# One encoder layer on eight cores: the recurrence's squares, taps and copies in another order, the memory keys and values prepared inside the attention, and the first head prepared over all PSUM banks

## The chip, the cores and the metric

The kernel runs on the 8 NeuronCores of one Trainium2 chip, one program on all of them with different data. The metric is the device time of the slowest core in microseconds (us). A core has TensorE (PE, matrix products into the eight banks of PSUM), VectorE (DVE), ScalarE (ACT), GpSimd (POOL) and SyncE (SP); each runs its own instructions strictly in order, and they wait for each other on semaphores. DMA transfers are issued from SP and from POOL.

## The reference

One layer for x of 2 x 8192 x 1024. The parts that this change touches:

```
h = rms_norm(x);  proj = h @ w_in          # 512 recurrence | 512 gate | 256 q latent | 128 kv latent | 32 rope key
for both directions:                        # RG-LRU, 512 channels
    xf = depthwise_conv(proj[:, :512], width 4)
    r, i = sigmoid(block_diag(xf, w_a)), sigmoid(block_diag(xf, w_i))
    a = exp(-8 r softplus(-lam));  b = sqrt(1 - a^2) * i * xf
    h_t = a_t h_(t-1) + b_t                 # scan over the sequence
# latent attention, 8 heads, 8192 keys
q, k, v from RMS-normalised latents;  q, k = rms_norm over 96 (64 + 32 rope);  rope on 32
o = softmax(q k^T / sqrt(96)) v
x = x + concat(norm(lru), norm(o)) @ w_out
# memory: 256 tokens, 4 heads of 128
mem_n = rms_norm(mem);  k, v = mem_n @ w_mem_kv;  k = rms_norm(k)
x = x + softmax(q k^T / sqrt(128)) v @ w_mem_o
x = x + convffn(x)
```

## The kernel before

Each core owns 2048 positions of one of the two sequences (CH = 2048) and sees the other three quarters too, since it computes all keys and the whole recurrence itself. The program is written by hand per engine, and the order of the work is the order of the code.

**Recurrence stage** (`pe_stage_a`, `act_stage_a`, `dve_stage_a`, `pool_stage_a`). A loop over `A_ITERS`, i from -5 to 24. Two things run through it, staggered: 21 blocks of the input projection, k (16 blocks of 512 positions for keys and recurrence, 4 for gate and q latent, one for two halo positions), and 22 windows of the recurrence, i (12 of 512 positions, then 5 forward and 5 backward of 409 or 410). Pass i does window i, the taps of window i+1, block k = i+2 and the first two units of block i+3. In one pass

- ACT squares block i+3 (L1186), does 8 tanh (L1196, L1206), 8 exponentials (L1226, L1228), 4 roots (L1232), and Ln and Exp for the norms (L1258, L1261);
- PE multiplies the gates (L878), projects six units of eight matmuls (L863), sums squares with ones (L905);
- DVE evacuates the units (L1503, L1505, L1511), turns the rope key (copies of the rope tables into TABK at L1513 and L1514, product at L1516), adds the convolution's taps 2, 1, 0 of one channel tile after another, each on the result of the last (L1538), does (i+1)x (L1610), the product with the root (L1646), the scan (L1652) and copies the state (L1655);
- POOL computes tap 3 (L791), casts the finished convolution for the gates (L797), and then issues the load of block i+4 (L804). X3 has two buffers.

Every fourth pass DVE also makes rope angles (L1681 to L1695) with two sines on ACT. All four engines end the stage together (`end_of_stage`: drain and a common semaphore).

**Memory stage.** mem is loaded row-wise (L666), normalised, transposed on PE (L646), multiplied with w_mem_kv (L837, L845); K is normalised (L1135 to L1141, L1429). A second `end_of_stage`.

**Attention stage.** First the q weights' rotated columns (L1702), copies of the key's rope part (L1707, L1708), rope tables of the own positions on 32 partitions in five blocks (L1440 to L1453), then head 0 is prepared by the same steps that later run beside another head (`side_plan`): for each of 16 key blocks k (PE L955, DVE copy L1744 and square L1746), v (PE L970, DVE L1755), kss (PE L963, DVE L1750), all through PSUM banks 6 and 7; rk (Ln and Exp on ACT, L1307, L1309); for five query blocks q, qss, qn (DVE L1760 to L1778, ACT L1152, L1154); then the scores of two halo positions (hq, hs, hx, hp, ho). Then `attention_steps`: for each of 8 heads 2 x 64 tiles, each with 2 matmuls for scores (L939), one exponential over 1024 columns (L1303) and 2 matmuls for values (L949), and beside them at fixed tile numbers the side steps of the next head. After 64 tiles the accumulators are copied out (L1730) and divided (L1734).

**Rest.** Output projection, memory cross-attention and ConvFFN; the change leaves their code as it is, but for where buffers lie.

## Time and profile before

| | |
|---|---|
| three runs | 2889.82 us median, 2886.83 to 2891.96 |
| the profiled execution | 2890.2 us, its slowest core (core 4) spans 2888.5 us |
| cores | 2879.6 to 2888.5 us, granted clock 0.876 to 0.879 |
| busy | PE 2128.0, DVE 1707.1, ACT 1979.0, POOL 262.9 us |

The span is what lies between the first and the last instruction of a core; busy is the sum of an engine's instructions. Below, a time that ends in decimals like 124.35 is a point counted from the span's start.

### The profile page before, as it was taken

The numbers are of one execution on the slowest core, as the hardware profiler recorded it, in microseconds if no ns is written. First come the engines' busy times: TensorE is split into PE (matmuls) and PEld (weight loads), VectorE is DVE, ScalarE is ACT, GpSimd is POOL, SyncE is SP. The second block draws the span as 40 slices with busy tenths as digits, with TensorE's granted clock in tenths as the row PEclk, the third lists the DMA queues.
The fourth block names the chain that finished last, engine by engine and source line by source line (L and its number), as shares of the span: only waits on it lengthen the run. The fifth ranks groups of instructions, "written<-read, shape, count | busy, mean of one in ns | idle before, by whom it ended". The sixth has DMA issues, their size and how long they took to land.

```text
span 2888.5 us, 39744 instructions; the slowest of 8 cores (2879.6 to 2888.5 us)
## 1 busy us (share of the span) xinstructions
PE 2128.0 (74%) x11350; PEld 920.8 (32%) x11350; DVE 1707.1 (59%) x2928; ACT 1979.0 (69%) x2404; POOL 262.9 (9%) x309
## 2 busy tenths in 40 slices
PE   4444444463113989898989898989967969999985
PEld 1111111121011434343433333333324434555542
DVE  3577878899745444444444434442135649988975
ACT  4666666688521889898989898989954645444430
POOL 1222222233110000000000000000010001110100
PEclk9777777885555999999999999999989989999998
DMA  7221212230030000000000000013010205332306
GB/s 143 30 33 29 37 30 33 31 47 1 14 74 1 1 1 1 1 1 1 1 1 1 1 1 1 1 30 77 1 47 1 21 10 56 41 45 26 41 8 117
DMA packets 98335, 74.87 MB, mean 26 GB/s; under 512 B 56624, under 2 KB 89680, under 8 KB 98128
## 3 DMA queue, kind: packets, MB, share of 16 engines
q0 software_dynamic: 81936, 46.54, 12.4%
q1 hardware_dynamic: 16192, 25.78, 3.6%
q8 instruction: 104, 1.70, 0.2%
q14 instruction: 103, 0.84, 0.1%
HBM read 110.45 MB, written 8.39 MB: 41 GB/s over the span
## 4 chain that ended last, share of the span: by engine, by line
PE 44%; DVE 19%; ACT 17%; issue 12%; DMA 5%; DVEq 1%; POOL 1%; ACTq 0%; SPq 0%; POOLq 0%
ACT arena L1303 12%; PE psum L939 12%; PE psum L949 10%; PE psum L1095 7%; DVE arena L1538 4%; PE psum L1109 4%; DMA arena<-xt 3%; PE psum L863 2%; DVE arena L1876 2%; DVE arena L1652 2%; PE psum L1046 1%; DMA arena<-posk 1%; PE psum L1027 1%; PE psum L1029 1%; PE psum L878 1%
## 5 line engine op out<-in xcount | busy, mean ns | idle before, releaser
L1303 ACT ACTIVATE arena<-psum,arena 128x1024 bf16<-128x1024 f32 x1024 | 1064.3, 1111 | 75.9 <-PE psum L939 64.3
L939 PE MATMUL psum<-arena 128*128 128x512 bf16 x2048 | 615.4, 382 | 41.7 <-ACT arena L1303 38.8
L949 PE MATMUL psum<-arena 128*128 128x512 bf16 x2048 | 618.7, 384 | 34.9 <-DVE arena L1730 34.3
L1095 PE MATMUL psum<-arena 128*128 128x412 bf16 (+1 forms) x1760 | 323.9, 337 | 5.1 <-DVE arena L1876 1.8
L1401 ACT ACTIVATE arena<-psum,arena 128x410 f32<-128x410 f32 (+1 forms) x220 | 149.7, 692 | 258.8 <-PE psum L1095 218.9
L878 PE MATMUL psum<-arena 128*128 128x512 bf16 (+2 forms) x176 | 64.4, 478 | 339.5 <-ACT arena L1206 324.2
L1876 DVE SCALAR_TENSOR_TENSOR arena<-psum,arena 128x410 f32<-128x410 f32 (+1 forms) x440 | 274.8, 643 | 45.6 <-ACT arena L1401 21.2
L939 PEld LDWEIGHTS psum<-arena 128*128 128x128 bf16 x2048 | 163.4, 97 | 393.2 <-issue 313.7
L863 PE MATMUL psum<-arena 128*128 128x512 bf16 (+1 forms) x1008 | 250.0, 401 | 33.8 <-DVE arena L1503 13.2
L949 PEld LDWEIGHTS psum<-arena 128*128 128x128 bf16 x2048 | 168.2, 97 | 170.9 <-issue 47.4
L1095 PEld LDWEIGHTS psum<-arena 128*128 128x128 bf16 x1760 | 168.6, 97 | 147.8 <-issue 15.9
L1538 DVE SCALAR_TENSOR_TENSOR arena<-arena 128x512 f32<-128x512 f32 (+2 forms) x264 | 191.6, 728 | 25.5 <-DVE arena L1516 3.5
L1109 PE MATMUL psum<-arena 128*128 128x410 bf16 (+1 forms) x880 | 173.7, 338 | 13.3 <-DVE arena L1892 13.1
L863 PEld LDWEIGHTS psum<-arena 128*128 128x128 bf16 x1008 | 100.4, 106 | 185.0 <-issue 99.9
L1730 DVE COPY arena<-psum 128x512 f32<-128x512 f32 x32 | 20.7, 688 | 223.6 <-PE psum L949 221.7
L1186 ACT ACTIVATE arena<-arena 128x4096 bf16<-128x4096 bf16 x16 | 57.8, 3615 | 131.6 <-DMA arena<-xt 131.6
L1744 DVE CAST arena<-psum 64x512 bf16<-64x512 f32 x128 | 87.4, 683 | 95.7 <-PE psum L955 95.4
L878 PEld LDWEIGHTS psum<-arena 128*128 128x128 bf16 x176 | 14.3, 101 | 379.5 <-issue 371.2
L1768 DVE TENSOR_TENSOR arena<-arena 128x410 f32<-128x410 f32 x40 | 23.6, 589 | 167.6 <-ACT arena L1154 167.6
L791 POOL TENSOR_SCALAR arena<-arena 128x512 f32<-128x512 f32 (+2 forms) x88 | 89.4, 1024 | 262.6 <-DVE arena L1610 262.6
L1734 DVE RECIPROCAL arena<-arena 64x256 f32<-64x256 f32 x64 | 110.6, 1740 | 2.7 <-DVE arena L1778 1.2
L1109 PEld LDWEIGHTS psum<-arena 128*128 128x128 bf16 x880 | 82.8, 98 | 91.8 <-issue 32.8
(217 smaller groups left out, 2752.2 us busy)
## 6 DMA issues: line engine op xcount, KB each, us to landing
arena<-xt POOLq DMA_DIRECT2D x20, 1024.0 KB, 8.9
arena<-w_up POOLq DMA_DIRECT2D x44, 256.0 KB, 5.7
arena<-xt SPq DMA_DIRECT2D x4, 1640.0 KB, 9.0
out<-arena SPq DMA_DIRECT2D x16, 410.0 KB, 15.9
arena<-w_down POOLq DMA_DIRECT2D x22, 256.0 KB, 11.1
arena<-w_in SPq DMA_DIRECT2D x1, 3072.0 KB, 33.3
arena<-w_in SPq DMA_DIRECT2D x1, 2048.0 KB, 14.8
arena<-w_mem_kv POOLq DMA_DIRECT2D x1, 2048.0 KB, 20.2
```

The costliest lines, as they stand in the source:

```text
L791: pool.tensor_scalar(out=XC3[:, ct, 0:n], in0=tap_src(w, ct, 3), scalar1=PP[:, cwo + ct * 4 + 3:cwo + ct * 4 + 4], scalar2=ppc("cb", 4 * k ...
L863: ins = pe.matmul(ps[g % 2][:, 0:n], lhsT=w3[:, kc, u * 128:(u + 1) * 128], rhs=x_of(k)[:, kc, :], start=(kc == 0), stop=(kc == 7))
L878: pe.matmul(ps[4 + 2 * (ct % 2) + gate][:, 0:n], lhsT=WGL4[k % 2][:, ct, gate, :], rhs=XCB3[:, ct, 0:n], start=True, stop=True).then_inc(g ...
L939: ins = pe.matmul(ps[2 * (i % 2) + half], lhsT=kt[:, t * 128:(t + 1) * 128], rhs=qt[:, q0 + 512 * half:q0 + 512 * (half + 1)], start=True, ...
L949: ins = pe.matmul(ps[4 + half], lhsT=vv3[:, t, :], rhs=PT[i % 4][:, 512 * half:512 * (half + 1)], start=(t == 0), stop=(t == NKT - 1))
L1095: ins = pe.matmul(ps[g % 5][:, 0:n + 2], lhsT=WUP4[j % 4][:, kc, s, :], rhs=HNT3[:, kc, t0:t0 + n + 2], start=(kc == 0), stop=(kc == 7))
L1109: ins = pe.matmul(ps[5 + gd % 3][:, 0:n], lhsT=WDN[r % 2][jj][:, k * 128:(k + 1) * 128], rhs=ACTT[r % 2][jj][:, q0:q0 + n], start=(jj == 0 ...
L1303: act.activation(out=PT[i % 4], in_=psum[:, b:b + 1024], func=AF.Exp, scale=RK[h % 2][:, i % NKT:i % NKT + 1]).then_inc(ex.s, ex.tick(i))
L1401: act.activation(out=c_[:, 0:n], in_=ps[(2 * it + s) % 5][:, 1:n + 1], func=AF.Identity, scale=PP[:, fwo + 3 * chn + 1:fwo + 3 * chn + 2], ...
L1538: ins = dve.scalar_tensor_tensor(out=out, in0=tap_src(w, ct, tp), scalar=cw, in1=out, op0=ALU.mult, op1=ALU.add)
L1734: dve.reciprocal(out=RB[0:64, c], in_=OC[64:128, c]).then_inc(o_rec.s, o_rec.tick(Q, step[3]))
L1876: dve.scalar_tensor_tensor(out=c_[:, 0:n], in0=ps[g % 5][:, tp:tp + n], scalar=PP[:, fwo + 3 * chn + tp:fwo + 3 * chn + tp + 1], in1=c_[:, ...
```

## The change

In the recurrence stage ACT squares block i+3 after the roots of pass i instead of at its beginning; POOL issues the load of block i+4 after the third cast instead of after the fourth; the taps of four channel tiles are staggered, so that a tap no longer follows the tap it builds on; the two copies into TABK and the scaling of the second weight block WY3 go to POOL (the latter from ACT), the forward state is saved per channel tile, and the second weight block is loaded only when the first has landed. The own positions' rope tables are made at the stage's end on 128 partitions; the sum of squares of the key's rope part is made once for all heads there (KRSS), and so are the loads of the attention's weights.

The memory stage and its `end_of_stage` go. Memory is loaded transposed, and its norm, keys and values become side steps of head 2 (which run beside head 1's tiles): mss, mtw, four times mk, mks, mkn, and four times mv, with roots as `pow` on POOL. w_mem_kv is loaded in two halves into one buffer.

Head 0 is prepared by a list of its own (`prologue_steps`) over banks 0 to 5 and 7, with key squares and value copies on ACT, and q, qss, qn spread between the key blocks. Its halo product (hp, ho) moves to tiles 3 to 12 of its own attention. For every head the key root is a `pow` on POOL over 128x64 instead of Ln and Exp on ACT.

```
+            for j in range(16):                       # side_plan, h == 1
+                at.setdefault(3 + j // 2, []).append(("hp", 0, j))
+            at.setdefault(12, []).append(("ho", 0)); t = 13
...
+            if h == 2:
+                put(4, "mss")
+                put(7, "mtw")
+                for j in range(4):
+                    put(10 + 8 * j, "mk", j)
+                    put(12 + 8 * j, "mks", j)
+                    put(15 + 8 * j, "mkn", j)
+                for j in range(4):
+                    put(46 + 3 * j, "mv", j)
...
+        def prologue_steps():
+            order = [nqb - 1] + list(range(nqb - 1))
+            for kb in range(NKB):
+                yield ("k", 0, kb)
+                yield ("v", 0, kb)
+                if kb:
+                    yield ("kss", 0, kb - 1)
+                if kb // 3 < nqb:
+                    yield (("q", "qss", "qn")[kb % 3], 0, order[kb // 3])
+            yield ("kss", 0, NKB - 1)
+            yield ("rk", 0)
+            yield ("hq", 0)
...
+            def root(buf, n, done, *key):             # POOL
+                pool.tensor_tensor(out=buf, in0=buf, in1=NEGH[:, 0:1].to_broadcast([128, n]), op=ALU.pow)
...
+                elif what == "mkn":                   # POOL, then DVE
+                    pool.wait_ge(side.s, side.at("mks", 2, step[2]))
+                    root(MKR, MEM, mk_rb, step[2])
...
+                if i == -2:                           # pool_stage_a
+                    pool.wait_ge(wy_in.s, wy_in.at("w"))
+                    for kc in range(8):
+                        ins = pool.tensor_scalar(out=WY3[:, kc, :], in0=STGY3[:, kc, :], scalar1=ppc("gat", kc), scalar2=None, op0=ALU.mult)
...
+                    pool.tensor_copy(out=TABK[64:96], in_=FC[32 * j:32 * j + 32]).then_inc(krc.s, krc.tick(k))
+                    pool.tensor_copy(out=TABK[96:128], in_=FS[32 * j:32 * j + 32]).then_inc(krt.s, krt.tick(k))
...
+                        if ct == 2:
+                            x_block(i + 4)
...
-                for ct in range(4):                   # dve_stage_a
-                    if 0 <= k < KB:
+                for ct in range(6):
+                    if 0 <= k < KB and ct < 4:
                         evac(k, 2 + ct)
...
-                        taps(w, ct)
+                        for tp, c in ((2, ct), (1, ct - 1), (0, ct - 2)):
+                            if 0 <= c < 4:
+                                tap(w, c, tp)
+                if i == NL:
+                    own_angles(dve)
...
+                if i > -3:                            # act_stage_a, behind the roots
+                    squares(i + 3)
```

**The pass of the recurrence.** On ACT, in the first pass and up to the second one's first tanh. Before (L1186 is the square of a block, L1196 the first tanh, L1232 the roots):

```order
L1186 ACTIVATE arena<-arena 128x4096
L1196 ACTIVATE arena<-psum,arena 128x512
L1206 ACTIVATE arena<-psum,arena 128x512
...
L1228 ACTIVATE arena<-arena 128x512
L1232 ACTIVATE arena<-arena 128x512 x4
L1258 ACTIVATE arena<-psum,arena 128x512
L1261 ACTIVATE arena<-arena 128x512
```

and now (L1258 the square, L1278 the first tanh, L1313 the roots, L1341 and L1344 Ln and Exp):

```order
L1278 ACTIVATE arena<-psum,arena 128x512
L1287 ACTIVATE arena<-psum,arena 128x512
...
L1309 ACTIVATE arena<-arena 128x512
L1313 ACTIVATE arena<-arena 128x512 x4
L1258 ACTIVATE arena<-arena 128x4096
L1341 ACTIVATE arena<-psum,arena 128x512
L1344 ACTIVATE arena<-arena 128x512
```

The square has moved from before the tanh to behind the roots. DVE in the same pass before, from (i+1)x to the root's product:

```order
L1610 SCALAR_TENSOR_TENSOR arena<-arena 128x512 x4
L1503 TENSOR_TENSOR arena<-psum,arena 128x512
L1538 SCALAR_TENSOR_TENSOR arena<-arena 128x512 x3
L1503 TENSOR_TENSOR arena<-psum,arena 128x512
L1538 SCALAR_TENSOR_TENSOR arena<-arena 128x512 x3
L1505 TENSOR_TENSOR arena<-psum,arena 128x512
L1538 SCALAR_TENSOR_TENSOR arena<-arena 128x512 x3
L1511 TENSOR_TENSOR arena<-psum,arena 64x512
L1513 COPY arena<-arena 32x512
L1514 COPY arena<-arena 32x512
L1516 TENSOR_TENSOR arena<-arena 64x512
L1538 SCALAR_TENSOR_TENSOR arena<-arena 128x512 x3
```

and now (L1677 is (i+1)x, L1577 to L1585 the evacuations, L1606 the taps):

```order
L1677 SCALAR_TENSOR_TENSOR arena<-arena 128x512 x4
L1577 TENSOR_TENSOR arena<-psum,arena 128x512
L1606 SCALAR_TENSOR_TENSOR arena<-arena 128x512
L1577 TENSOR_TENSOR arena<-psum,arena 128x512
L1606 SCALAR_TENSOR_TENSOR arena<-arena 128x512 x2
L1579 TENSOR_TENSOR arena<-psum,arena 128x512
L1606 SCALAR_TENSOR_TENSOR arena<-arena 128x512 x3
L1585 TENSOR_TENSOR arena<-psum,arena 64x512
L1588 TENSOR_TENSOR arena<-arena 64x512
L1606 SCALAR_TENSOR_TENSOR arena<-arena 128x512 x6
```

Still twelve taps, but now one, two, three and six of them behind the four evacuations; the two copies are gone.

**Head 0.** DVE before, one key block, repeated 16 times ahead of the five query blocks:

```order
L1744 CAST arena<-psum 64x512
L1746 TENSOR_TENSOR arena<-arena 64x512
L1755 CAST arena<-psum 128x4x64
L1750 TENSOR_SCALAR arena<-psum 128x4
```

and now, three key blocks with one query block, repeated five times (L1846 is the key block's copy, L1807 and L1809 are q, L1816 to L1826 qn):

```order
L1846 CAST arena<-psum 64x512 [waits s_side,s_bk_mm]
L1807 COPY arena<-psum 128x410 [waits s_bq_mm]
L1809 TENSOR_TENSOR arena<-arena 96x410 [waits s_side]
L1846 CAST arena<-psum 64x512 [waits s_bk_mm] x2
L1816 TENSOR_TENSOR arena<-arena 128x410 [waits s_bq_rb]
L1818 TENSOR_SCALAR arena<-arena 64x410 [waits s_bq_w]
L1819 TENSOR_TENSOR arena<-arena 32x410
L1820 TENSOR_TENSOR arena<-arena 32x410
L1823 TENSOR_TENSOR arena<-arena 32x410 [waits s_bq_w]
L1826 COPY arena<-arena 32x410 [waits s_bq_w]
```

Squares, value copies and the per-block sums have left DVE.

**Memory beside head 1's tiles.** DVE now (L1905 is mss, L1910 mtw, L1916 and L1918 mk, L1922 mks, L1927 mkn; L1883 to L1895 are the keys and values of head 2, L1873 is head 1's division); before, only the rows from L1883 on stood here:

```order
L1905 TENSOR_SCALAR arena<-psum 128x256
L1883 CAST arena<-psum 64x512
L1885 TENSOR_TENSOR arena<-arena 64x512
L1895 CAST arena<-psum 128x4x64
L1910 SCALAR_TENSOR_TENSOR arena<-arena 128x256 x8
L1890 TENSOR_TENSOR arena<-psum,arena 128x4
...
L1916 COPY arena<-psum 128x256
L1918 TENSOR_TENSOR arena<-arena 128x256
L1890 TENSOR_TENSOR arena<-psum,arena 128x4
L1922 TENSOR_SCALAR arena<-psum 128x256
...
L1927 SCALAR_TENSOR_TENSOR arena<-arena 128x256
```

L1910 and L1927 each wait for a root on POOL over 256 columns, and what follows them on DVE waits with them.

## Rows read from the trace of the kernel before

**Rows 1.** Windows: length; PE, PEld, DVE, ACT, POOL busy; clock; DMA share, GB/s.
```profile
0.00:124.35 124.35, 53.73 (x206) 21.20 (x206) 59.59 (x111) 59.79 (x76) 22.94 (x40) 0.87 0.55 99
124.35:553.40 429.05, 202.36 (x780) 77.54 (x780) 329.42 (x497) 296.54 (x371) 94.57 (x113) 0.74 0.21 32
553.40:774.35 220.95, 91.00 (x376) 33.38 (x376) 196.07 (x286) 176.90 (x272) 65.04 (x74) 0.68 0.11 17
946.74:2122.67 1175.93, 1086.17 (x6101) 428.21 (x6099) 467.57 (x868) 1100.19 (x1115) 3.15 (x4) 0.98 0.04 7
```

**Rows 2.** Timeline of one recurrence pass, ACT and POOL: start, duration, instruction, idle before it.
```profile
199.50 3.62 ACT L1186 ACTIVATE arena<-arena 128x4096 bf16<-128x4096 bf16 x1 [12.55 <-DMA arena<-xt]
226.88 0.94 POOL L804 DMA_DIRECT2D arena<-xt  x1
235.11 3.62 ACT L1186 ACTIVATE arena<-arena 128x4096 bf16<-128x4096 bf16 x1 [11.27 <-DMA arena<-xt]
```

**Rows 3.** Waits of DVE, 124.35 to 553.4: us in total, times, longest.
```profile
DVE arena L1610 <- ACT arena L1206: 59.2, 29, 7.0
DVE arena L1503 <- PE psum L863: 12.2, 11, 1.6
```

**Rows 4.** Timeline of DVE and PE in the same pass.
```profile
205.80 0.69 DVE L1610 SCALAR_TENSOR_TENSOR arena<-arena 128x512 f32<-128x512 f32 x1 [7.04 <-ACT arena L1206]
207.91 4.43 PE L863 MATMUL psum<-arena 128*128 128x512 bf16 x12
211.57 0.69 DVE L1503 TENSOR_TENSOR arena<-psum,arena 128x512 f32<-128x512 f32 x1 [1.59 <-PE psum L863]
212.18 2.47 DVE L1538 SCALAR_TENSOR_TENSOR arena<-arena 128x512 f32<-128x512 f32 x3
214.57 0.69 DVE L1503 TENSOR_TENSOR arena<-psum,arena 128x512 f32<-128x512 f32 x1
221.93 0.42 DVE L1514 COPY arena<-arena 32x512 f32<-32x512 f32 x1
```

**Rows 5.** Timeline of the start.
```profile
43.04 6.70 ACT L1178 ACTIVATE arena<-arena 128x768 bf16<-128x768 f32 x8
55.79 0.88 POOL L804 DMA_DIRECT2D arena<-xt  x1 [47.72 <-PE psum L863]
56.70 3.81 POOL L791 TENSOR_SCALAR arena<-arena 128x512 f32<-128x512 f32 x4
58.06 1.07 DVE L1516 TENSOR_TENSOR arena<-arena 64x512 bf16<-64x512 f32 x1
95.62 0.69 DVE L1610 SCALAR_TENSOR_TENSOR arena<-arena 128x512 f32<-128x512 f32 x1 [15.84 <-ACT arena L1206]
```

**Rows 6.** The page's DMA issues: KB each, median us to landing.
```profile
arena<-w_in SPq DMA_DIRECT2D x1, 3072.0 KB, 33.3
```

**Rows 7.** Timeline between the recurrence's end and the first exponential at 946.74.
```profile
786.41 0.20 ACT L1261 ACTIVATE arena<-arena 128x2 f32<-128x2 f32 x1
864.79 0.68 DVE L1744 CAST arena<-psum 64x512 bf16<-64x512 f32 x1 [0.17 <-DVE arena L1719]
910.21 0.59 DVE L1768 TENSOR_TENSOR arena<-arena 128x410 f32<-128x410 f32 x1 [2.09 <-ACT arena L1154]
913.30 0.26 DVE L1778 COPY arena<-arena 32x410 bf16<-32x410 bf16 x1
```

**Rows 8.** Exponentials beside head 1's steps, PE's wait in the attention, and a memory matmul.
```profile
1030.34 1.11 ACT L1303 ACTIVATE arena<-psum,arena 128x1024 bf16<-128x1024 f32 x1 [5.79 <-PE psum L939]
PE psum L949 <- DVE arena L1730: 34.3, 7, 5.2
1077.42 15.18 ACT L1303 ACTIVATE arena<-psum,arena 128x1024 bf16<-128x1024 f32 x15
813.31 1.05 PE L837 MATMUL psum<-arena 128*128 128x256 bf16 x8
```

**Rows 9.** The only power on POOL: durations in ns, shortest, median, longest.
```profile
L640 POOL TENSOR_TENSOR arena<-arena x2: 548/559/570, 797.2 to 801.3; 128x1 f32<-128x1 f32 x2
```

697 lines of the change are left out of this document (401 added, 296 removed).

## The prediction, made before the changed kernel ran

> **What bounds the kernel now.** I read the windows by stage first [rows 1]: start 124.35 us, twelve recurrence passes of 512 columns 429.05 us (35.8 each), nine of 410 columns 220.95 us, then to the first exponential 172.39 us (946.74 − 774.35), attention 1175.93 us, the rest 765.8 us, which the change leaves alone. In the twelve passes no engine is full: DVE 329.4 of 429, ACT 296.5, PE 202.4. The timeline of a pass says why [rows 2]: POOL issues the load of a block at 226.88, behind its last cast, and ACT, whose next instruction is that block's square, starts it at 235.11 after 11.27 us of idling; the tanh stand behind it. So the pass is a ring: load, square, tanh, DVE, cast, load. DVE feels it as waits for tanh, 59.2 us [rows 3]. The nine later passes have no square of this kind, and DVE is busy 196 of 221 us. Between 786.4 and 946.7 lie the memory stage, the rope tables and head 0, all short chains through two banks [rows 7]. In the attention ACT (1100) and PE (1086 of 1176) are both nearly full [rows 1], but seven times PE waits for DVE's copy of the accumulators, 34.3 us in all, and ACT for PE, 5.8 us the first time [rows 8].
>
> **The change, part by part.** The sum is made against the span of 2888.5 us; the execution took 2890.2, the median of the three runs is 2889.8.
>
> *Start, −21.* Before, the first key-rope product ends at 59.1, and the first (i+1)x is at 95.62, of which DVE waited 15.84 for the square behind the fourth load [rows 5]. The new weight scaling on POOL is limited by the second weight block, which landed 33.3 us after an issue at 2.6 [rows 6], about 36; I leave it there, since it is now issued later but with less beside it. ACT took 0.84 us for one of the eight pieces; POOL took about 1.0 for 512 columns of a two-step op [rows 5], so up to 1.5 for 768: 12 us, done at 48, the two copies 49, the product 50, against 59. The third block's load then goes out at 49 (before 55.8), lands in about 11 (8.2 in steady state [rows 2], slower here), and after it come square 3.6, its sums 3.4, two units 6.8, gates 1.0, table and two tanh 2.6: 77, against 95.6. DVE's own path would be ready at 69. That gives 18.6, and 2.4 more in that pass by the items below.
>
> *Twelve passes, −84.* The square now stands behind the roots, where its block was loaded a pass earlier: the load's wait is gone, and DVE becomes the limit. From 429 I take all of DVE's larger waits (79 us, of which [rows 3] has 71): 350. Two copies a pass leave DVE, 0.42 each and a gap [rows 4]: 12 x 0.95 = 11. The taps: three last 2.47 together, and what follows starts 2.39 after them (212.18 to 214.57) [rows 4]; with 0.75 for the last one alone, a tap that waits for its forerunner comes 0.86 after it ((2.47 − 0.75)/2), one that doesn't 0.67 (2.39 − 1.72). Eight of the twelve wait: 0.37 for each of 48 triples, 18. That leaves 321. New waits: the evacuations now come sooner one after another, after one tap or two, while a unit of eight matmuls takes 3.0 to 3.4 us where PE has just been idle (twelve in 4.43 [rows 4]). I add 2.0 a pass, 24 us: 345. The bounds are 321 (no wait) and 372 (every unit at the lower level, 31 us a pass). POOL's copies and the earlier load cost nothing: POOL was busy 95 of 429. ACT's pass is 24 us, below 28.
>
> *Nine short passes, −9.* Eight have taps, 1.5 each, less 3 for PE.
>
> *The stage's end, +8.* DVE gets ten operations on 514 columns for the own angles (5.5), the rotated weights, and ten small ones for the tables (4) behind two sines. What covered them, DVE's idling for the last norms, is about 3 us.
>
> *To the first exponential, −100.* Before, 160.3 from the end at 786.4. The memory stage, the tables and their DMA waits go wholly. Head 0: before, 16 key blocks and one query block ran from 864.8 to 913.6 [rows 7], four more query blocks and the halo followed, one chain after another. Now three key blocks and a query run together, limited by DVE: three copies 2.0, q 1.3, the tail of qn 3.35 (910.21 to 913.56) [rows 7], the wait for ACT between the third copy and qn (square 0.6, value copy 0.4, Ln, Exp: 2.3), PE 1.3: 10.3, five times 51.5. The last block, the key root on POOL, the halo scores and their exponential: 7, and a start of 1. Together 60; bounds 45 (DVE's work alone) and 75.
>
> *Attention, +13.* ACT loses Ln and Exp of the key root, 0.6 in seven heads: −4. The step qn no longer stands before the accumulators' copy in the first two heads' tiles, because their plans are shifted by 9 and 13 tiles: two of the seven stalls go, −13. PE gets nine pieces of eight matmuls at 0.9 to 1.05 [rows 8] and small ones, in tiles where it has no slack; each tile has its own 1.0 us anyway: +6.5. Then the roots. L1910 and L1927 wait for POOL's power over 256 columns, and behind them on DVE are the evacuations that PE waits for. A power over one column took 0.56 us [rows 9]; how much of that is per column no row tells. From below 2 ns (a two-step op, 1.0 us for 512 [rows 5]), from above 560 ns. I take the geometric middle, 34 ns: 8.7 us for 256 columns. The plan leaves three tiles, about 3.6 us. mtw: 5 late and eight products of 0.45; mkn: 4 late, four times. Together 24. With nothing per column it would be 5, the cost of the products.
>
> The Trainium skill (GPSIMD Engine Reference, § 3.1 Elementwise — side-by-side cycle accounting) counts about 12 cycles per element for code with data-dependent branches, against 1 to 3 for straight loops. By 12 cycles at its 1.2 GHz a power over 256 columns is an estimated 2.6 us, the roots would hide, and the sum would come out some 19 us lower; no row here shows a wide power. The same page (§ 4.1 Engine selection) advises against elementwise work there, "~2× slower for 2-input ops". That speaks against the scaling and the roots moving, not against the copies.
>
> Sum: −21 −84 −9 +8 −100 +13 = −193, so a span of 2695.5 and a time of 2697.
>
> **The rivals.**
> *PE paces the pass.* At the lower clock four units of 3.4 us come one after another, and DVE ends a pass after 2.8 + 13.6 + 1.5 + 4.2 + 2.9 + 4.9 = 30 to 31 us. Against it: a denser pass idles PE less. For it: the clock is 0.74 in this window [rows 1], between its two levels 1.2 and 2.4 GHz, in alternation. Twelve times 2.5: 2727.
> *The roots are slow.* At 100 ns a column a root takes 25.6 us; five times 22 late instead of the 24 counted, and 4 more in head 0: 2697 + 90 = 2787.
> *Slower than before, by the same instruction but for its whole duration.* If the per-column cost is c, the attention stalls by 5 x (256c − 3.6) and head 0 by 64c. The rest of the change gives 217; it is used up at c = 0.175 us. At 0.25 us the time is 2890 − 217 + 318 = 2991. [rows 9] allows it; a fixed cost that large for one column is the reason to doubt it.
> *Better.* The power costs little, and PE keeps the higher level in denser passes: −19 and −24: 2654.
> *The change doesn't do what it says:* the ring could stay if the load were still late. It is issued one cast earlier but needed some 20 us later, so I give it nothing.
>
> **How the numbers follow.** Main case 0.55 (2665 to 2730), PE paces 0.15, slow roots 0.12, better 0.13, slower 0.03, and 0.02 for something near no change. The range that leaves no more than two in ten outside is 2640 to 2755. A change within 0.2% (6 us) can't be told from none by this kernel's runs. Faster 0.96, same 0.01, slower 0.03.
>
> **What would show it.** A pass period of 28 to 29 us in the recurrence, ACT's square without a DMA wait, DVE 90% busy; the first (i+1)x at 77; the recurrence's last state copy near 660; the first exponential some 80 us after it; five stalls of PE for the accumulators' copy instead of seven; POOL's five wide powers at about 9 us each, and DVE waiting for them. The prediction is wrong if the passes stay above 31 us, if head 0 takes over 75, or if a wide power takes more than 25 us.

## The result, and the profile after

The changed kernel takes 2940.68 us (median of four runs, 2934.2 to 2946.51) where the kernel before takes 2888.65 (2886.83 to 2891.96): ratio 1.0178, 95% interval 1.0149 to 1.0208. It is slower by 1.8%. Predicted were 2697, with a range of 2640 to 2755. Some executions of any of these kernels run some per cent longer, with a lower granted clock on part of the cores; all times and ratios here leave them out. The profiled execution took 2934.2 us, its slowest core (core 2) spans 2932.5, against 2888.5 before.

The windows by stage, core 2, columns as in [rows 1]: the start up to the first state copy, twelve passes of 512 columns, nine of 410, and the attention from its first exponential to its last.

```profile
0.00:115.40 115.40, 57.09 (x202) 21.99 (x206) 57.00 (x108) 55.06 (x70) 46.16 (x55) 0.88 0.59 108
115.40:477.50 362.10, 220.38 (x765) 83.41 (x780) 327.65 (x473) 295.80 (x369) 131.43 (x137) 0.78 0.25 38
477.50:689.30 211.80, 91.96 (x434) 35.29 (x440) 192.47 (x284) 176.91 (x272) 92.66 (x92) 0.65 0.16 22
774.50:2166.20 1391.70, 1092.89 (x6114) 445.92 (x6237) 487.66 (x901) 1099.35 (x1102) 286.99 (x18) 0.91 0.04 8
```

Beside [rows 1]:

| stage | before | predicted | after |
|---|---|---|---|
| start | 124.4 | 103.4 | 115.4 |
| twelve passes | 429.1 | 345.1 | 362.1 |
| nine passes | 221.0 | 212.0 | 211.8 |
| to the first exponential | 172.4 | 80.4 | 85.2 |
| attention | 1174.9 | 1187.9 | 1391.7 |
| rest | 766.9 | 766.9 | 766.3 |

(Attention and rest are cut at the start of the last exponential, 2121.6 before.) Up to the first exponential the change gains 172.2 us, and the attention loses 216.8. The waits of core 2 between 960 and 1250, beside head 1's tiles, say where (us in total, times, longest):

```profile
ACT arena L1408 <- PE psum L1020: 213.0, 22, 41.1
PE psum L1053 <- DVE arena L1890: 189.4, 5, 40.1
DVE arena L1927 <- POOL arena L709: 152.7, 4, 39.0
...
DVE arena L1910 <- POOL arena L709: 39.2, 1, 39.2
```

Read it from below: DVE's mtw (L1910) and mkn (L1927) wait for POOL's root (L709) 39.2 and 152.7 us; PE's product for the values (L1053) waits 189.4 us for DVE's step kss (L1890), which stands behind them; ACT's exponentials (L1408) wait 213.0 us for PE. POOL's roots by shape, from the groups between 700 and 2200 (busy us, mean ns, idle before):

```profile
L709 POOL TENSOR_TENSOR arena<-arena 128x256 f32<-128x256 f32 x5 | 205.6, 41116 | 110.8 <-DVE arena L1905 76.5 <-DVE arena L1922 34.3
L709 POOL TENSOR_TENSOR arena<-arena 128x64 f32<-128x64 f32 x8 | 84.3, 10536 | 830.0 <-DVE arena L1890 786.8 <-DVE arena L1854 43.2
```

A root over 256 columns takes 41.1 us; the prediction had 8.7. One of the five in the timeline: the root starts, PE, ACT and DVE come to a stop within five microseconds, and all start again when it ends.

```profile
1033.83 41.12 POOL L709 TENSOR_TENSOR arena<-arena 128x256 f32<-128x256 f32 x1 [7.55 <-DVE arena L1922]
...
1038.20 2.20 ACT L1408 ACTIVATE arena<-psum,arena 128x1024 bf16<-128x1024 f32 x2 [1.10 <-PE psum L1020]
1038.53 0.59 PE L1020 MATMUL psum<-arena 128*128 128x512 bf16 x2
1075.05 0.48 DVE L1927 SCALAR_TENSOR_TENSOR arena<-arena 128x256 bf16<-128x256 f32 x1 [38.47 <-POOL arena L709]
1075.71 0.16 DVE L1890 TENSOR_TENSOR arena<-psum,arena 128x4 f32<-128x4 f32 x1 [0.17 <-DVE arena L1927]
...
1076.02 0.37 PE L1053 MATMUL psum<-arena 128*128 128x64 bf16 x4 [36.89 <-DVE arena L1890]
...
1078.25 1.12 ACT L1408 ACTIVATE arena<-psum,arena 128x1024 bf16<-128x1024 f32 x1 [37.85 <-PE psum L1020]
```

At the start, what answers to [rows 5] and [rows 6]: POOL's scaling of the second weight block (L789) begins at 45.79, behind its landing, and takes 17.49 us; the third block's load (L780) goes out behind it at 65.38, and ACT's square waits 19.94 us for it.

```profile
45.79 17.49 POOL L789 TENSOR_SCALAR arena<-arena 128x768 bf16<-128x768 f32 x8 [37.93 <-DMA arena<-w_in]
...
65.38 0.95 POOL L780 DMA_DIRECT2D arena<-xt  x1 [0.61 <-POOL arena L806]
...
75.98 3.62 ACT L1258 ACTIVATE arena<-arena 128x4096 bf16<-128x4096 bf16 x1 [19.94 <-DMA arena<-xt]
...
88.11 0.69 DVE L1677 SCALAR_TENSOR_TENSOR arena<-arena 128x512 f32<-128x512 f32 x1 [1.70 <-ACT arena L1287]
```

In the twelve passes ACT no longer waits for the load at all, and DVE waits 3.6 us for tanh, where it waited 59.2 [rows 3]:

```profile
DVE arena L1677 <- ACT arena L1287: 3.6, 7, 0.8
```

But DVE is as busy as before, 327.65 us against 329.4, though it has two copies less a pass. The groups of DVE in these passes (first the kernel before, then after) show the product with the root, L1646 before and L1723 after, and the evacuations:

```profile
L1646 DVE TENSOR_TENSOR arena<-arena 128x512 f32<-128x512 f32 x44 | 29.9, 739 | 1.2 <-DVE arena L1695 0.7 <-DVE arena L1478 0.5
```

```profile
L1723 DVE TENSOR_TENSOR arena<-arena 128x512 f32<-128x512 f32 x44 | 39.5, 959 | 1.2 <-DVE arena L1801 0.7 <-DVE arena L1550 0.5
L1577 DVE TENSOR_TENSOR arena<-psum,arena 128x512 f32<-128x512 f32 x48 | 32.1, 689 | 15.8 <-PE psum L881 15.2
```

The same instruction takes 959 ns instead of 739. One by one, the 11 of the 44 with no POOL operation beside them take 0.685 us, the 9 beside both table copies (L804, L806) 1.09, and the 18 beside a cast (L831) 1.01 to 1.10. The evacuations, which read one operand from PSUM, take 0.69 whatever POOL does.

### The profile page after: what moved, and what is told of

Same layout as the page of the kernel before. It is cut to its first block, busy times and chain, and to the rows that moved or that the text cites. A ratio compares the mean times of both kernels' runs of the same rounds, so it can differ in the third digit from the quotient of the medians.

```text
span 2932.5 us, 39722 instructions; the slowest of 8 cores (2920.9 to 2932.5 us)
## 1 busy us (share of the span) xinstructions
PE 2145.4 (73%) x11270; PEld 942.3 (32%) x11422; DVE 1679.2 (57%) x2844; ACT 1974.1 (67%) x2386; POOL 641.4 (22%) x376
## 4 chain that ended last, share of the span: by engine, by line
PE 44%; DVE 17%; ACT 14%; issue 12%; POOL 8%; DMA 2%; DVEq 1%; ACTq 0%; SPq 0%; POOLq 0%
PE psum L1020 12%; PE psum L1032 11%; ACT arena L1408 9%; POOL arena L709 7%; PE psum L1198 7%; PE psum L1212 4%; DVE arena L1729 3%; PE psum L881 2%; DVE arena L1606 2%; DVE arena L2023 2%; DMA arena<-w_in 1%; PE psum L1149 1%; PE psum L896 1%; PE psum L1130 1%; PE psum L1132 1%
## 5 line engine op out<-in xcount | busy, mean ns | idle before, releaser
L1408 ACT ACTIVATE arena<-psum,arena 128x1024 bf16<-128x1024 f32 x1024 | 1066.7, 1112 | 289.1 <-PE psum L1020 274.7
L1020 PE MATMUL psum<-arena 128*128 128x512 bf16 x1996 | 607.8, 384 | 54.4 <-ACT arena L1408 48.5
L1032 PE MATMUL psum<-arena 128*128 128x512 bf16 x1977 | 605.8, 386 | 30.8 <-DVE arena L1869 24.9
L709 POOL TENSOR_TENSOR arena<-arena 128x64 f32<-128x64 f32 (+1 forms) x13 | 289.9, 22297 | 940.8 <-DVE arena L1890 786.8
L1020 PEld LDWEIGHTS psum<-arena 128*128 128x128 bf16 x2048 | 167.1, 98 | 396.0 <-issue 313.9
L881 PE MATMUL psum<-arena 128*128 128x512 bf16 (+1 forms) x989 | 246.4, 405 | 19.8 <-DVE arena L1577 12.3
L1032 PEld LDWEIGHTS psum<-arena 128*128 128x128 bf16 x2048 | 166.9, 98 | 158.2 <-issue 37.0
L1198 PEld LDWEIGHTS psum<-arena 128*128 128x128 bf16 x1760 | 169.1, 97 | 147.4 <-issue 15.8
L1606 DVE SCALAR_TENSOR_TENSOR arena<-arena 128x512 f32<-128x512 f32 (+2 forms) x264 | 181.4, 744 | 4.6 <-DVE arena L1588 2.6
L1053 PE MATMUL psum<-arena 128*128 128x64 bf16 x448 | 31.6, 193 | 189.8 <-DVE arena L1890 189.4
L881 PEld LDWEIGHTS psum<-arena 128*128 128x128 bf16 x1008 | 104.3, 107 | 167.6 <-issue 78.4
L757 POOL DMA_DIRECT2D arena<-w_up x44 | 38.7, 889 | 472.9 <-PE psum L1198 378.2
L923 PE MATMUL psum<-arena 128*128 128x512 bf16 (+1 forms) x133 | 54.2, 576 | 114.3 <-ACT arena L1258 110.6
L825 POOL TENSOR_SCALAR arena<-arena 128x512 f32<-128x512 f32 (+2 forms) x88 | 96.0, 1100 | 157.9 <-DVE arena L1677 157.6
L1883 DVE CAST arena<-psum 64x512 bf16<-64x512 f32 x112 | 76.2, 681 | 87.4 <-PE psum L1038 87.3
L831 POOL CAST arena<-arena 128x512 bf16<-128x512 f32 (+2 forms) x88 | 82.9, 947 | 172.3 <-DVE arena L1606 171.1
## 6 DMA issues: line engine op xcount, KB each, us to landing
arena<-w_in SPq DMA_DIRECT2D x1, 3072.0 KB, 22.4
arena<-w_in SPq DMA_DIRECT2D x1, 2048.0 KB, 14.3
```

The lines of the kernel that those rows point to most:

```text
L709: pool.tensor_tensor(out=buf, in0=buf, in1=NEGH[:, 0:1].to_broadcast([128, n]), op=ALU.pow).then_inc(done.s, done.tick(*key))
L825: pool.tensor_scalar(out=XC3[:, ct, 0:n], in0=tap_src(w, ct, 3), scalar1=PP[:, cwo + ct * 4 + 3:cwo + ct * 4 + 4], scalar2=ppc("cb", 4 * k ...
L881: ins = pe.matmul(ps[g % 2][:, 0:n], lhsT=w3[:, kc, u * 128:(u + 1) * 128], rhs=x_of(k)[:, kc, :], start=(kc == 0), stop=(kc == 7))
L1020: ins = pe.matmul(ps[2 * (i % 2) + half], lhsT=kt[:, t * 128:(t + 1) * 128], rhs=qt[:, q0 + 512 * half:q0 + 512 * (half + 1)], start=True, ...
L1032: ins = pe.matmul(ps[4 + half], lhsT=vv3[:, t, :], rhs=PT[i % 4][:, 512 * half:512 * (half + 1)], start=(t == 0), stop=(t == NKT - 1))
L1198: ins = pe.matmul(ps[g % 5][:, 0:n + 2], lhsT=WUP4[j % 4][:, kc, s, :], rhs=HNT3[:, kc, t0:t0 + n + 2], start=(kc == 0), stop=(kc == 7))
```

## The experiments

All edits are of the changed kernel or of the run named. Times are those of the profiled execution; ratios to the kernel before have their 95% interval. Stages are cut as above, on each run's slowest core. The time of a head is from its first exponential to the next head's. A median is that of a run's executions, or, where eight cores are named, of the cores of the profiled one.

| run | us | ratio | twelve passes | first exponential | attention |
|---|---|---|---|---|---|
| changed kernel | 2934.2 | 1.0178 (1.0149 to 1.0208) | 362.1 | 774.5 | 1391.7 |
| memory roots on ScalarE | 2749.7 | 0.9506 (0.9491 to 0.9521) | 362.4 | 781.0 | 1197.0 |
| all roots on ScalarE | 2743.7 | 0.9489 (0.9473 to 0.9504) | 362.2 | 774.9 | 1196.0 |
| roots spread, on GpSimd | 2746.8 | 0.9493 (0.9472 to 0.9513) | 362.4 | 777.4 | 1197.3 |
| new start order | 2733.9 | 0.9449 (0.9434 to 0.9464) | 365.1 | 766.2 | 1195.8 |
| ring | 2806.8 | 0.9695 (0.9676 to 0.9715) | 413.9 | 835.3 | 1199.4 |
| taps in a row | 2751.3 | 0.951 (0.9496 to 0.9524) | 365.3 | 779.9 | 1198.7 |
| shared scaling | 2725.8 | 0.9416 (0.9402 to 0.943) | 360.5 | 755.8 | 1196.0 |
| copies behind taps | 2715.8 | 0.9404 (0.9388 to 0.942) | 357.4 | 750.1 | 1195.2 |
| copies on DVE | 2725.2 | 0.9433 (0.9421 to 0.9445) | 361.5 | 757.5 | 1196.1 |
| memory behind key blocks | 2718.1 | 0.9404 (0.9392 to 0.9416) | 360.9 | 752.9 | 1192.5 |
| the two together | 2712.7 | 0.9388 (0.9376 to 0.94) | 356.1 | 748.6 | 1192.3 |

The runs fall into three groups, each on another chip, and the kernel before ran again beside each: its median was 2893.7 us beside the first four runs below the changed kernel, 2894.2 beside ring, taps, shared scaling and the run with the widths, and 2889.5 beside the last four. The ratios take this out, the times do not. The last four are also 1 to 3 us shorter than the shared scaling in the part behind the attention, whose code is the same (768.2 to 769.9 against 771.1, medians of the eight cores). So small differences are read by stage, as medians of the eight cores: one core alone can be off, as the 365.1 of the new start order, where seven cores have 362.1 to 362.5 and the eight of the run before it 362.2 to 362.7.

**Memory roots on ScalarE.** The five roots leave POOL:

```
-                    root(MKR, MEM, mk_rb, step[2])               # POOL
+                elif what == "mkn":                              # ACT
+                    act.wait_ge(side.s, side.at("mks", 2, step[2]))
+                    act_root(act, MKR, mk_rb, step[2])           # Ln, then Exp with scale -0.5
```

> The changed kernel, but the five roots of the memory steps (mtw and four mkn, 128x256) are Ln and Exp on ScalarE instead of a power on GpSimd; the key roots stay powers. Theory A, the wait: the changed kernel loses its time because DVE stands behind each wide power, 41.1 us long, and PE's evacuations stand behind DVE (DVE waited 39.2 us once and 152.7 us four times, PE 189.4). Then about 187 us come back, less 4 for ten ScalarE instructions of some 0.4 us: 2934 - 187 + 4 = 2751, between 2742 and 2760, and the second head of the attention takes about 150 us like the others, up to 156. Theory B, the steps themselves: a good part of the loss is the memory's extra products and copies beside head 1, which have no slack there. Then the time stays above 2775 and that head above 175 us.

Measured: a median of 2750.5 us. The attention is 1197.0 us instead of 1391.7, and its window shows the clock back at 0.98 (it was 0.91):

```profile
781.00:1978.00 1197.00, 1082.32 (x6114) 442.84 (x6237) 487.44 (x901) 1101.07 (x1111) 81.46 (x13) 0.98 0.05 10
```

ACT's ten instructions take 414 to 418 ns each, 4.2 us. So the five waits are worth 190 us of the time (2940.7 − 2750.5; by the two ratios 194), and theory A holds. The second head, though, was still about 16 us longer than before, so theory B is true of a small part.

**All roots on ScalarE.**

```
-            root(RK[0], NKT, rk, 0)                              # POOL
+                elif what == "rk":                               # ACT, Ln and Exp
+                    act_root(act, RK[h % 2], rk, h)
```

> As the run before it, and the key roots (128x64, one for each of eight heads) are Ln and Exp on ScalarE too. Theory A: only head 0's root lies on the path (10.5 us; Ln and Exp take about 0.7), the other seven are hidden on GpSimd and cost ScalarE 0.6 each when they come back: -10 + 4 = -6 against the run before it, so about 2745. Rival: the other seven delay the halo scores behind them as well; then it is 10 us or more faster than the run before it.

Measured: 2743.7 (median 2744.4), 6.1 below the run before it, where 10 less 4 were expected. The first exponential comes 80.0 us after the last state copy (694.9 to 774.9) instead of 85.1, and the attention is 1 us shorter: the size was met with other parts. The other roots were not all hidden. The first head takes 149.0 us instead of the 153.5 of the changed kernel. There POOL makes head 1's key root (10.52 us) ahead of the memory's squares (L720), and these then run beside a sum of DVE (L1823) that reads both operands from SBUF:

```profile
843.10 10.52 POOL L709 TENSOR_TENSOR arena<-arena 128x64 f32<-128x64 f32 x1 [69.40 <-DVE arena L1890]
853.59 3.62 POOL L720 TENSOR_TENSOR arena<-arena 128x2048 bf16<-128x2048 f32 x1
853.84 3.79 DVE L1823 TENSOR_TENSOR arena<-arena 32x410 bf16<-32x410 f32 x1
...
868.44 0.58 DVE L1823 TENSOR_TENSOR arena<-arena 32x410 bf16<-32x410 f32 x1
```

The sum takes 3.79 us instead of 0.58, on all eight cores, and tiles 64 to 79 take 24.0 us. With the roots on ScalarE POOL makes the squares at 725.5, ahead of the attention: on two of the eight cores a sum is slow there too, beside head 0's preparation, but none in the attention, and these tiles take 19.6 or 19.7 on every core. Head by head, in us, before and here (the last one to its last exponential):

```
head               0      1      2      3      4      5      6      7
before           149.8  149.1  149.8  148.1  149.9  149.0  150.3  128.8
changed kernel   153.5  358.1  150.6  149.7  149.9  150.5  150.5  128.8
all on ScalarE   149.0  165.2  151.3  150.4  150.5  150.6  150.3  128.7
```

The roots' waits are 358.1 − 165.2 = 193 us on this core; the memory steps without them still cost 165.2 − 149.1 = 16. On six of the eight cores this head takes 168 us here, so by the median of the cores the waits are 356.6 − 168.0 = 189 and the steps up to 19.

**Roots spread, on GpSimd.** What if the slow root stays, but nobody stands in line for it?

```
-                put(7, "mtw")
+                put2(48, "mtw")
...                                                    # two memory keys beside each of the heads 2 and 3
+                    put2(6 + 50 * j, "mks", ...)
+                    put2((48, 110)[j], "mkn", ...)
```

> The changed kernel with all its powers on GpSimd, but the memory steps are spread over the tiles of heads 1 to 4 so that 40 tiles or more lie between what starts a wide power and the step that waits for it (about 47 us for 41). Nothing else differs. Theory A: the power costs only what waits for it; DVE's waits for it vanish and the time is that of the run with memory roots on ScalarE, 2742 to 2757. Rival, contention: a power that runs 205 us beside DVE slows DVE or the others while it runs; then DVE's copies and reciprocals in those heads take longer than 0.68 us and 1.3 us, the heads take over 155 us each, and the time is above 2770.

Measured: a median of 2746.9, as with the roots on ScalarE (2750.5 and 2744.4). The line of the powers: 13 of them, the longest 41.3 us, about as before, and the only one waited for is head 0's.

```profile
L719 POOL TENSOR_TENSOR arena<-arena x13: 10513/10533/41267, 766.1 to 1753.5; 128x64 f32<-128x64 f32 x8, 128x256 f32<-128x256 f32 x5
...
who waited for it (us, times):
  DVE arena L1843: 10.8, 1
```

205 us of power beside the attention cost nothing that the time shows. The duration was never the price; the queue behind it was. This also rules out that a running power slows the others. DVE's rope product reads both operands from SBUF; 11 of its 40 lie wholly inside a power, and none is longer than the rest:

```profile
L1829 DVE TENSOR_TENSOR arena<-arena x40: 577/578/580, 723.2 to 1808.1; 32x410 f32<-32x410 f32 x40
```

**Widths.** Powers of constant data on POOL, where it was idle.

```
+                    for n in (1, 4, 16, 64, 128, 256, 512):
+                        probe(("p", n), pool.tensor_tensor(out=PRC[:, 0:n], in0=PRB[:, 0:n], in1=NEGH[:, 0:1].to_broadcast([128, n]), op=ALU.pow))
```

> The run with all roots on ScalarE, with powers of constant data on GpSimd beside head 4's and 5's tiles, where it is idle otherwise: 128 partitions by 1, 4, 16, 64, 128, 256 and 512 columns, then 32 and 64 partitions by 256 columns, then two products of 128x256 and 128x512. Their results are used by nothing. Theory A, a fixed price per element of a column: a line through 10.5 us for 64 and 41.1 us for 256, 0.160 us a column and 0.3 us to start, so 0.46, 0.9, 2.9, 10.5, 20.7, 41.1 and 82 us. With fewer partitions it is either the same (each of its cores works its own partitions) or falls in proportion. Rival: the price depends on the data (an iteration that ends sooner for 2.0), then 64 and 256 columns differ from 10.5 and 41.1 by over 10%. The products should take some 0.5 to 1.1 us.

Measured, by shape (busy us, mean ns); the run's time of 2745.0 us is that of the run with all roots on ScalarE:

```profile
L725 POOL TENSOR_TENSOR arena<-arena 128x512 f32<-128x512 f32 x1 | 81.9, 81914 | 0.1
L725 POOL TENSOR_TENSOR arena<-arena 128x256 f32<-128x256 f32 x1 | 41.1, 41113 | 0.1
L728 POOL TENSOR_TENSOR arena<-arena 32x256 f32<-32x256 f32 x1 | 41.1, 41105 | 0.1
...
L730 POOL TENSOR_TENSOR arena<-arena 128x512 f32<-128x512 f32 x1 | 1.2, 1183 | 0.1
...
L729 POOL TENSOR_TENSOR arena<-arena 128x256 f32<-128x256 f32 x1 | 0.7, 728 | 0.1
L725 POOL TENSOR_TENSOR arena<-arena 128x1 f32<-128x1 f32 x1 | 0.6, 579 | 0.1
```

A straight line: (81914 − 41113)/256 = 159 ns a column, and about 0.35 us for the instruction. These constant data and the sums of squares take the same (41.11 and 41.12 us), and the number of partitions does not matter (64 take 41.11 too). A product of the same 256 columns (L729) takes 0.73 us, a 56th. The one-column power of [rows 9] at 0.56 us was mostly the fixed part, and nothing in it told how large the other part is.

**New start order.** POOL issues the third load and makes the copies first, and scales the second weight block behind them.

```
-                if i == -2:                                       # the scaling, ahead of table copies and load
...
                 if not 0 <= w < NL:
                     x_block(i + 4)
+                if i == -2:                                       # the scaling
```

> As the run with all roots on ScalarE, but in GpSimd's first pass the two table copies and the issue of the third block's load stand ahead of the scaling of the second weight block instead of behind it. In the changed kernel the scaling begins at 45.8 and takes 17.5 us, so the copies ended at 64.8 and the load went out at 65.4, and the square waited 19.9 us for it. Theory A, the load behind the scaling is the loss of the start: the load goes out near 46, lands near 57, and the first (i+1)x comes at about 70 instead of 88; -16 to -19 us against the run with all roots on ScalarE, about 2728. Rival: the scaling then ends at the same 63, the taps of the first window wait for it, and the load runs beside other transfers more slowly; the gain is under 10 us.

Measured: a median of 2734.0, −10.3 against the run with all roots on ScalarE. POOL's timeline:

```profile
45.78 0.88 POOL L771 DMA_DIRECT2D arena<-xt  x1 [8.82 <-PE psum L872]
47.30 17.46 POOL L826 TENSOR_SCALAR arena<-arena 128x768 bf16<-128x768 f32 x8 [0.64 <-DMA arena<-w_in]
64.89 0.60 POOL L790 COPY arena<-arena 32x512 f32<-32x512 f32 x1
...
66.53 4.46 POOL L811 TENSOR_SCALAR arena<-arena 128x512 f32<-128x512 f32 x4 [0.30 <-POOL arena L792]
```

The load goes out at 45.78 as expected, and the first (i+1)x comes at 82.1, not at 70: the second block's table copies and the taps now stand behind the scaling (64.89). Both accounts were half right: the gain of 10.3 lies between theirs. The stall moved from the load to the next thing behind the same 17.5 us.

**Shared scaling.** ScalarE takes four of the eight pieces.

```
-                    for kc in range(8):                           # POOL
+                    for kc in range(4):
+                if i == -2:                                       # ACT
+                    for kc in range(4, 8):
+                        ins = act.activation(out=WY3[:, kc, :], in_=STGY3[:, kc, :], func=AF.Copy, scale=ppc("gat", kc))
```

> As the run with the start's new order, but four of the eight pieces of the second weight block are scaled by ScalarE (0.84 us each before) behind the first blocks' norms, where it idles 13.2 us now. GpSimd then ends its part near 56 instead of 64.8, and the second block's table copies, DVE's product and PE's next sums come 8 us sooner. Theory: -6 to -8 us against that run, about 2727, and the first tanh near 73.5 instead of 80.8. Rival: PE's sums wait for something else by then (the third block's evacuation), and less than 3 us come.

Measured: a median of 2725.8, −8 against the new start order (the start takes 100.9 us instead of 107.8, medians of the eight cores). The first (i+1)x is at 76.1, about what the prediction gave the change as it stood (77).

**Ring.** ACT's square and the load back where they were.

```
+                if i > -3:                                        # first in ACT's pass
+                    squares(i + 3)
...
-                        if ct == 2:                               # POOL
+                        if ct == 3:
                             x_block(i + 4)
```

> As the run with all roots on ScalarE, but ACT squares block i+3 at the beginning of the pass again and the load of block i+4 goes out behind the fourth cast, as in the kernel before; taps, table copies and scaling stay as changed. Theory A, the ring of load, square, tanh, DVE and cast set the pass before: the twelve passes go from 30.2 us each to 34 to 35.5, ScalarE waits about 10 us a pass for the load again, +45 to +65 us against the run with all roots on ScalarE. Rival, the taps and the copies that left DVE gave most of what the passes gained (67 us): then the ring costs less than 25 us.

Measured: twelve passes of 413.9 us instead of 362.2, +51.7, and 2806.8 in all; the ratio rests on two executions. The start is 12 us longer too (130.0 against 117.8) and the nine passes 2 shorter (209.6 against 211.9, medians of the eight cores). ACT waits for the load and DVE for tanh again:

```profile
ACT arena L1249 <- DMA arena<-xt: 97.9, 12, 10.7
DVE arena L1685 <- ACT arena L1280: 49.9, 29, 5.4
```

So of the 67 us that the twelve passes gained, 52 are the ring. The other 15 (429.1 − 413.9) are what the rest of the change brings in the ring's presence. Taps and copies undone one at a time, below, give 3 and nothing there, so most of the 15 is assigned by no run. Nor was it tested which of the two edits, square or load, opens the ring.

**Taps in a row.**

```
-                for ct in range(6):
+                for ct in range(4):
-                        for tp, c in ((2, ct), (1, ct - 1), (0, ct - 2)):
+                        for tp, c in ((2, ct), (1, ct), (0, ct)):
```

> As the run with all roots on ScalarE, but the taps 2, 1, 0 of a channel tile follow each other again, three behind each evacuation. Theory A, the prediction's term: a tap that waits for its forerunner comes 0.86 us after it instead of 0.67, 0.37 us a triple, 48 triples in the twelve passes and 32 in the short ones: +18 and +12, in all +30 us. Rival: three taps between two evacuations give PE the time for the next unit, so DVE's waits for PE go (the changed kernel's passes are 1.4 us longer than predicted) and the time rises by less than 12 us or falls.

Measured: +3.0 us in the twelve passes and +4.1 in the nine by the medians of the eight cores (365.4 against 362.4, 216.0 against 211.9), 7 in these stages, and 8 in all (medians 2752.6 against 2744.4), the rival's case. DVE idles 8.5 us more before taps (10.2 against 1.7), but waits 3.4 us less for PE (11.8 against 15.2), and its product with the root takes 908 ns instead of 959, since the casts come earlier.

**Copies on DVE, copies behind the taps.** Two answers to the slow product. The first gives DVE its two copies back:

```
+                    dve.tensor_copy(out=TABK[64:96], in_=FC[32 * j:32 * j + 32])
+                    dve.tensor_copy(out=TABK[96:128], in_=FS[32 * j:32 * j + 32])
```

> As the run with the shared scaling, but DVE makes the two table copies again (0.42 us each), as in the kernel before. Theory A, the slowing: what the copies saved DVE (10 us in twelve passes) the slower product and scan took back (9.3 and 2 us), so the time stays within 3 us of the run with the shared scaling, 2726. Rival, the prediction's term: DVE sets the pass and the copies cost 0.95 us in each of twelve, +11 us.

Measured: a median of 2725.3 against 2725.8, where the part behind the attention is 3 us shorter without an edit; the ratios are 0.9433 and 0.9416, with intervals that overlap. The twelve passes take 361.5 against 361.2 and the nine 214.0 against 211.8 (medians of the eight cores). So moving the copies to POOL bought nothing in the twelve passes and 2 us in the nine. The product with the root does not come back to 739 ns when the copies have left POOL:

```profile
L1724 DVE TENSOR_TENSOR arena<-arena 128x512 f32<-128x512 f32 x44 | 34.6, 847 | 1.6 <-DVE arena L1802 1.1 <-DVE arena L1547 0.5
```

Of the 220 ns a product that the changed kernel loses, the copies beside it are 112 (4.9 us in the passes, and 2.1 at the scan); the other 108 are the casts, which slow 18 of the 44 products and slowed 6 before. With the copies on DVE what it saves on product and scan (7 us) and what the copies take (10) nearly cancel.

The second edit leaves the copies on POOL, behind the four tap products:

```
                         pool.tensor_scalar(out=XC3[:, ct, 0:n], in0=tap_src(w, ct, 3), ...)
+                    table()                                       # the two copies, after the four
```

> As the run with the shared scaling, but GpSimd makes the two table copies of a block behind its four tap products instead of behind the casts at the end of the pass. In the changed kernel the copies ran beside DVE's product with the root, and that product took 1.09 us where a GpSimd operation ran beside it and 0.685 alone. Theory, GpSimd and DVE slow each other where both work in SBUF: at the new place the copies stand beside evacuations and single taps, the product goes back to about 0.69 us, and the twelve passes lose 0.6 to 0.9 us each: -7 to -10 us against the run with the shared scaling, about 2718. Rival: the slowing moves to the evacuations and taps that now stand beside the copies, or PE is what the pass waits for, and the time stays within 3 us.

Measured: a median of 2716.3, −9.5. The twelve passes take 356.2 instead of 361.2, −5.0 (medians of the eight cores; −3.1 on the slowest); of the rest 2.7 lie behind the attention, where nothing was edited. Against the copies on DVE, a run of its own group, it is 5.3 in the twelve passes and 2.0 in the nine. The group of the product:

```profile
L1739 DVE TENSOR_TENSOR arena<-arena 128x512 f32<-128x512 f32 x44 | 34.6, 847 | 1.2 <-DVE arena L1817 0.7 <-DVE arena L1565 0.5
```

The product falls from 959 to 847 ns, not to 690: the last casts still run beside it. 5 us come back there and 2 at the scan (1308 to 1262 ns), and part goes to slower taps (90.6 us against 88.3) and to PE (16.3 us of waits against 14.3). The expectation of 7 to 10 us in the passes was too high.

**Memory behind the key blocks.**

```
-                put(4, "mss")
+                put2(53, "mss")
...
+            if h in (3, 4):
+                for j in (0, 1):
+                    put2(53 + 8 * j, "mk", 2 * h - 6 + j)         # mks 3 tiles later, mkn 6
```

> As the run with the shared scaling, but the memory steps stand behind the key blocks of heads 2 to 5 (tile 53 on) instead of among those of head 2, so that the key blocks keep their tiles, in step with the four reciprocals at tiles 8, 14, 20 and 26. With all roots on ScalarE the head that runs beside the memory steps took 165.2 us where it took 149.1 in the kernel before, 13.9 of it more in its first 64 tiles, with waits of 2 to 4 us about tile 9. Theory A, the place: the pieces' own time is about 6.5 us, the rest comes from copies and reciprocals that stand in each other's way; -7 to -10 us, about 2718. Rival, the work: nine products of eight matmuls and the copies cost the same wherever they stand; within 3 us.

Measured: the attention takes 1192.5 us instead of 1196.0, −3.5 (by the median of the eight cores too), between the two theories; the ratio intervals of the two runs just overlap. Heads 1 to 4 take 152.9, 154.0, 153.9 and 152.9 instead of 165.9, 151.0, 150.5 and 150.4: 11.7 us above the 602 that four heads without memory take (150.5 each), against 15.8 where they stand together (617.8). So the pieces themselves cost about 12 us, and only 4 was their place.

**The two together.**

> The two edits of the runs before it together (table copies behind the tap products, memory steps behind the key blocks), on the run with the shared scaling. They touch different stages, so their gains add: 2726 - 8 - 8 = 2710, between 2704 and 2720, a ratio to the kernel before of 0.937.

Measured: 2712.7 (median 2712.8), ratio 0.9388, inside the expected range, but not by its terms: the twelve passes give 4.9 and the attention 3.5 (medians of the eight cores, 361.2 to 356.3 and 1195.7 to 1192.2) where 8 and 8 were added. The gains do add; the other 4 to 5 us lie in stages that neither edit touches. This version beats both kernels, the one before by 6.1%.

## Why the prediction was wrong, by its own steps

**The step that failed: the roots, 24 us for 193.** The wait was seen, with its place, those who stand behind it and its rule: DVE waits for 256c − 3.6 us, five times. With the measured 0.159 to 0.161 us a column this rule gives 37 to 37.6, and PE's wait in the timeline is 36.89 (37.9 in the mean of the five). What failed is c. [rows 9] bounded it by 2 and 560 ns, a factor of 280, and I took the geometric middle of the two bounds, 34 ns. A middle is no measurement. The prediction's text said that the change turns slower at c = 0.175; the true value is 0.160. By the same rule that is a span of 2888.5 − 217 + 197 = 2868.5, still faster; the other 64 us up to 2932.5 are the terms below. So of the miss of 237 us the roots' cost per column is 173. Such a bound should have carried far more weight for the slow side than 0.03: on a logarithmic scale between 2 and 560, everything above 175 is a fifth, and everything above 100 three tenths.

The Trainium skill (GPSIMD Engine Reference, § 3.1 Elementwise — side-by-side cycle accounting) has data-dependent branching at about 12 cycles an element. The prediction's estimate from it, 2.6 us for 256 columns, is not borne out: 41.1 were measured, and at the 1.2 GHz that the section uses 159 ns are an estimated 191 cycles. The Trainium skill (GPSIMD Engine Reference, § 4.1 Engine selection) prefers VectorE for elementwise work, with GpSimd "~2× slower for 2-input ops". A product of 128x512 agrees roughly, 1.18 us on GpSimd against 0.685 on DVE; the power is far outside that factor.

**A small cost that was missed.** During each wait PE idles, and the granted clock falls. Three windows from the stall shown above (columns as in [rows 1]):

```profile
1037.00:1076.00 39.00, 2.13 (x12) 0.80 (x10) 0.78 (x3) 2.29 (x3) 37.95 (x1) 0.59 0.00 0
1076.00:1079.00 3.00, 2.98 (x14) 1.55 (x15) 1.25 (x3) 0.75 (x1) 0.00 (x0) 0.50 0.00 0
1082.00:1085.00 3.00, 2.55 (x12) 1.00 (x11) 1.51 (x4) 2.33 (x3) 0.96 (x1) 1.00 0.02 5
```

After it PE works at 0.50, 1.2 GHz, for the first few microseconds: the eight products of a memory key (L1094) take 1.91 us there, where a memory matmul of the same shape took 1.05 [rows 8]. What this adds is small and not measured apart: the head lost 193 us on this core and 189 by the median of the cores, and PE's five waits alone are 189.4, so it is at most some 4 us of them.

**Head 0's root.** 10.5 us instead of 2.2. The stretch to the first exponential still came out at 85.2 us, predicted were 80; with the root on ScalarE it is 80.0. Of the 85.2, 23.3 lie ahead of the first key block (712.61 − 689.3), where 12 + 8 were counted, and 61.9 behind it, where 60 were. The repeated group of three key blocks and a query takes 9.5 to 9.7 us (DVE's L1816 at 718.91, 728.61 and 738.14) where 10.3 was worked out. Apart from the root that step was right.

**Twelve passes, −84 for −67.** The ring was read rightly: ACT's wait for the load is gone, and putting it back costs 52 us. The two smaller edits were over-valued. The copies, −11 in the sum, brought nothing: beside them on POOL DVE's product went from 847 to 959 ns (4.9 us) and the scan from 1261 to 1308 ns (2.1 us), 7 of the 10 us that they take on DVE, and the passes did not follow the rest. The product had already gone from 739 to 847 ns by the casts, which the prediction did not count either. I had written that the copies on POOL "cost nothing" because POOL was busy 95 of 429 us; busy time was the wrong question, whom they run beside the right one. The Trainium skill (SBUF — State Buffer, Who interferes with whom) states that a DVE instruction with two SBUF inputs contends with a GpSimd instruction that reads SBUF, and one with at most one SBUF input, outside the 2-port modes, does not. The rows of copies, casts and products agree: the product slows from 0.685 to 1.09 us, the evacuation from PSUM stays at 0.69, and the sum beside POOL's squares takes 3.79 us instead of 0.58. The power is an exception: it reads SBUF too, and DVE's rope product keeps its 578 ns beside it. The staggered taps, −18 in the twelve passes and −12 in the nine, are worth 3.0 and 4.1: most of their gain became waits for PE and slower products.

**Nine short passes, −9:** −9.2. The total was right, by luck of terms: the taps were counted 12 and gave 4, the copies were counted nothing there and gave 2, and the rest is assigned by no run.

**Start, −21 for −9.** The start varies from run to run and from core to core: the same code took 111.8 to 121.0 us on the 32 cores of the changed kernel and the three runs that only move roots, with medians of 114.3 to 117.8, where the kernel before has 122.8. So the gain is 5 to 9. The scaling on POOL took 2.19 us a piece, where I had taken 1.5 as an upper bound from a row of another shape, and the second weight block was there at 45.8 instead of 36, because it is now issued behind the first (at 23.2, landing 22.4 us later by the page; before, 33.3 us from an issue at 2.6, [rows 6]). I left its landing where it was though the change moves its issue by 20 us. The third load stood behind both, at 65.4 instead of 49. The prediction also read the "~2×" for 2-input operations against the scaling, which has one tensor input; on POOL it takes 2.6 times what it takes on ScalarE (2.19 against 0.84).

**Attention without the roots, −11 for +21.** This is read from the run with all roots on ScalarE (1196.0 against 1174.9), which gives ACT its Ln and Exp back; with the memory roots alone there it is +22. The first two heads' stall at the accumulators' copy did shrink: PE waits for it 24.9 us instead of 34.3 [rows 8], with the roots on either engine.

```profile
PE psum L1032 <- DVE arena L1869: 24.9, 7, 4.9
```

But the count of waits stayed seven, and the tiles behind paid the rest. In head 0, tiles 64 to 79 take 19.6 us instead of 25.0 and tiles 80 to 111 take 40.5 instead of 36.1; in the changed kernel tiles 64 to 79 took 24.0, for the sum that stood beside POOL's squares, 4.4 us that the prediction had nowhere. So −13 should have been about −1 in head 0, and nothing in head 1: the step qn costs what it costs wherever it stands. The memory's pieces cost 16, where 6.5 + 5 was said; 11.7 is what they cost behind the key blocks. The heads without memory take about 1 us more than before, and this stays open: it is seen in tiles 16 to 47 of each (18.0 and 17.7 us for 16 tiles, before 17.5 and 17.4), with the roots on either engine.

## What to carry to other kernels

Where an edit rests on an instruction that the trace shows in one small shape only, its price per column is unknown, and the forecast has to name the price at which the sign turns and give that side real weight. Price a wait by who stands behind it: the same five powers of 41 us cost about 190 us of the kernel with three tiles of cover and nothing with forty. An engine with idle time isn't free: ask which of DVE's instructions with two operands in SBUF run beside what is given to GpSimd.
